# A hybrid encoder layer in split fp32: exchanging two loops of the product tile, passes and token blocks

## The chip, the core and the metric

The kernel runs on one core of a Trainium2 chip. The metric is the device time of one execution, in microseconds (us). Engines are named as the profile names them: PE is TensorE's matmul, PEld its weight load, DVE is VectorE, ACT is ScalarE, POOL is GpSimd, SP is SyncE, which only issues transfers here.

## What is computed

One layer for two groups of tokens, 1024 of a new stream and 32 of a running one, 1056 in all, with a model width of 1024 and a hidden width of 2816:

```python
n = rmsnorm(h, g_mix); z = n @ w_in
a_out, s_re, s_im = ssm_branch(z[..., :512], ...)      # scan over time, then two gated products
p_out, p_hist = pool_branch(z[..., 512:1024], ...)     # trailing means of 2, 4, 8, 16 tokens
merged = sigmoid(gate_ssm) * a_out + sigmoid(gate_pool) * p_out
h = h + merged @ w_out
n2 = rmsnorm(h, g_ffn)
h = h + (silu(n2 @ w_gate) * (n2 @ w_up)) @ w_down
y = rmsnorm(h, g_final)
```

Inputs, weights and results are fp32. The matrix products are the bulk of the work.

## The kernel before

Activations lie with channels on the 128 partitions and the 1056 tokens along the free dimension. Each large product is made of tiles of 128 output channels by all 1056 tokens. A tile occupies three PSUM banks, one for each block of 352 tokens (`BLK`); `bank_a` and `bank_b` are two such triples, and tiles alternate between them, so that DVE or ACT empties one triple while PE fills the other. `aux` is the remaining pair of banks.

The precision comes from a split of both operands: ACT copies a landed slab of weights (`stage`) to a rounded part `w_hi`, POOL writes the remainder to `w_lo`, and activations are split likewise (`x_hi`/`x_lo`, later `y_`, `hg_`, `f_`, `pl_`). A product is the sum of three passes: high times high, high weights times low activations, low weights times high activations. All operands of these passes have the type fp32r.

The function `tile` (from L447 on) writes the matmuls of one tile. It first waits until the triple has been emptied (`evac_done`), then goes over the contraction pieces (`terms`: 8 pieces of 128 channels for most tiles, 4 for the two products behind the scan, 2 in the product with `w_ffn_down`, 1 in the pooling product). For each piece it issues nine matmuls of 128 by 128 weights on 352 tokens at L461, three passes for three blocks. All go on adding into their bank; the first matmul of each bank clears it (`start`). One signal, `tile_done`, goes up with the tile's last matmul, and only then do DVE and ACT read the triple and does ACT overwrite the slab of weights. Every matmul call carries its own weight load; nothing in the program loads weights once for several matmuls.

The order of PE's work is the order of the program text. The very first slab has a loop of its own (L514), which the change doesn't touch. Other matmuls that are named later: L603 and L604, plain fp32, add two products into the same columns of one bank of `aux`; L693, plain fp32 transposes at the end, eight for a token tile, four to a bank.

Of the kernel before, what the change touches and what calls it, by code (L numbers as in the profile page):

```python
# [76 lines left out]
def hybrid_layer(nc, t_in, t_out):  # L77
    ctx = ExitStack()
    with ctx:
        def sb(name, shape, dt=F32, stack=ctx):  # L80
            return stack.enter_context(nc.sbuf_tensor(name, shape, dt))
# [15 lines left out]
        w_hi = sb("w_hi", [P, 2, SLAB], F32R)  # L97
        w_lo = sb("w_lo", [P, 2, SLAB], F32R)
# [349 lines left out]
        def _(pe):  # L448
            def tile(t, banks, slot, terms, hi, lo, ready=None, halfway=None):


                if not (isinstance(t, int) and t < 2):
                    pe.wait_ge(evac_done, t - 1)
                for i, (col, k) in enumerate(terms):
                    if halfway is not None and 2 * i == len(terms):
                        halfway()
                    if ready is not None:
                        pe.wait_ge(ready, k + 1)
                    for step, (w, x) in enumerate(((w_hi, hi), (w_hi, lo), (w_lo, hi))):
                        for b in range(3):  # L460
                            mm = pe.matmul(banks[:, b, 0:BLK], w[:, slot, col:col + P],  # L461
                                           x[:, k, b * BLK:(b + 1) * BLK],
                                           start=(i == 0 and step == 0), stop=(i == len(terms) - 1 and step == 2))
                mm.then_inc(tile_done, 1)
# [54 lines left out]
            for s in range(4):  # L519
                if s:  # L520
                    pe.wait_ge(lo_ready, s + 1)
                    tile(s, bank_b if s % 2 else bank_a, s % 2, ALL, x_hi, x_lo)
                if s == 0:
                    pe.wait_ge(prm_used, 2)
                    rstd_rows(1, diag)
# [23 lines left out]
            def pool_group(g, after_first=None):  # L549

                s0, t0 = 4 * g + S_POOL, 5 * g + T_POOL
                pe.wait_ge(lo_ready, s0 + 1)
                tile(t0, bank_a, 0, ALL, x_hi, x_lo)
                if after_first is not None:
                    after_first()
                pe.wait_ge(lo_ready, s0 + 2)
                tile(t0 + 1, bank_b, 1, ALL, x_hi, x_lo)
                pe.wait_ge(lo_ready, s0 + 3)
                tile(t0 + 2, bank_a, 0, ALL, x_hi, x_lo)
                pe.wait_ge(lo_ready, s0 + 4)  # L560
                pe.wait_ge(pooled_lo, g + 1)
                hi, lo = pl_hi[:, :].unsqueeze(1), pl_lo[:, :].unsqueeze(1)
                tile(t0 + 3, bank_b, 1, [(0, 0)], hi, lo)

                if not isinstance(g, int):
                    pe.wait_ge(np_evac, g)
                pe.transpose(aux[0:HIST, 0, 0:P], UP[:, SEQ:SEQ + HIST], ident[:, :])
                pe.transpose(aux[0:HIST, 0, P:2 * P], UP[:, T + HIST:T + 2 * HIST], ident[:, :]).then_inc(np_turned, 1)
                pe.wait_ge(evac_done, t0 + 4)
                tile(t0 + 4, bank_b, 1, [(P, 0)], hi, lo)  # L570
# [862 lines left out]
```

## Time and profile before

| What | Value |
| --- | --- |
| Median of three runs (lowest, highest) | 1383.84 us (1382.25 to 1385.69) |
| Span of the profiled execution | 1384.4 us |
| PE busy | 1334.2 us, 96% of the span |
| DVE busy | 681.9 us, 49% |
| ACT, POOL busy | 304.8 us and 307.8 us |
| Share of the closing chain on L461 | bank_a 39%, bank_b 38% |

No time outside the span is given for the profiled execution: its span, 1384.4 us, lies within the three runs, 0.6 us above their median, so the span is read as the execution's own time. A matmul's recorded length overlaps that of the next, so the rate of PE is read from the starts of its matmuls, or from the time that the chain gives for a whole tile, and not from the mean length of one.

### The profile page before, as it was taken

The numbers are of one execution on the slowest core, as the hardware profiler recorded it, in microseconds if no ns is written. First come the engines' busy times: TensorE is split into PE (matmuls) and PEld (weight loads), VectorE is DVE, ScalarE is ACT, GpSimd is POOL, SyncE is SP. The second block draws the span as 40 slices with busy tenths as digits, with TensorE's granted clock in tenths as the row PEclk, the third lists the DMA queues.
The fourth block names the chain that finished last, engine by engine and source line by source line (L and its number), as shares of the span: only waits on it lengthen the run. The fifth ranks groups of instructions, "written<-read, shape, count | busy, mean of one in ns | idle before, by whom it ended". The sixth has DMA issues, their size and how long they took to land.

```text
span 1384.4 us, 19221 instructions
## 1 busy us (share of the span) xinstructions
PE 1334.2 (96%) x8306; PEld 1320.3 (95%) x8306; DVE 681.9 (49%) x696; ACT 304.8 (22%) x325; POOL 307.8 (22%) x131
## 2 busy tenths in 40 slices
PE   6999699999999999999999999999999999999997
PEld 5988599999999999999999999999999999999996
DVE  5895279860546643324434343434343434343355
ACT  6112221142432222212111111111111111111124
POOL 6111121221222224412222222222222222211210
PEclk9999899999999999999999999999999999999998
DMA  8408641224303351111111111111111111111103
GB/s 258 112 16 145 96 113 66 80 74 101 131 25 92 107 182 40 44 43 46 47 45 45 45 45 45 45 45 43 42 40 42 44 45 45 45 45 46 46 16 126
DMA packets 134895, 95.64 MB, mean 69 GB/s; under 512 B 15165, under 2 KB 122973, under 8 KB 134858
## 3 DMA queue, kind: packets, MB, share of 16 engines
q1 hardware_dynamic: 134794, 95.10, 24.5%
q8 instruction: 26, 0.43, 0.1%
q14 instruction: 11, 0.09, 0.0%
q10 hardware_dynamic: 64, 0.02, 0.0%
HBM read 74.40 MB, written 17.43 MB: 66 GB/s over the span
## 4 chain that ended last, share of the span: by engine, by line
PE 81%; DVE 11%; issue 3%; SPq 2%; DMA 2%; POOL 0%; ACT 0%; DVEq 0%
PE bank_a L461 39%; PE bank_b L461 38%; DMA stage<-in_w_in 1%; DVE f_u L934 1%; DVE hT L934 1%; SPq L348 1%; PE aux L582 1%; DVE tmp_a L934 1%; DVE tmp_b L934 1%; SPq L354 1%; DVE sc_a L934 1%; SPq L322 1%; DVE S L934 1%; DVE pt L934 0%; DVE UT L934 0%
## 5 line engine op out<-in xcount | busy, mean ns | idle before, releaser
L891 POOL TENSOR_TENSOR w_lo<-stage,w_hi 128x1024 fp32r<-128x1024 f32 x110 | 260.8, 2371 | 996.3 <-ACT w_hi L705 996.3
L705 ACT ACTIVATE w_hi<-stage 128x1024 fp32r<-128x1024 f32 x110 | 114.0, 1037 | 797.4 <-PE bank_b L461 495.4
L461 PE MATMUL bank_b<-hg_hi,w_hi 128*128 128x352 f32 x528 | 114.8, 326 | 0.0
L461 PE MATMUL bank_b<-hg_lo,w_hi 128*128 128x352 f32 x528 | 114.7, 325 | 0.0
L461 PE MATMUL bank_a<-hg_lo,w_hi 128*128 128x352 f32 x528 | 114.2, 324 | 0.0
L461 PE MATMUL bank_a<-hg_hi,w_hi 128*128 128x352 f32 x528 | 113.8, 323 | 0.0
L461 PE MATMUL bank_b<-hg_hi,w_lo 128*128 128x352 f32 x528 | 113.8, 324 | 0.0
L461 PE MATMUL bank_a<-hg_hi,w_lo 128*128 128x352 f32 x528 | 113.2, 323 | 0.0
L934 DVE TENSOR_TENSOR hT<-bank_a,hT 128x1056 f32<-128x1056 f32 x48 | 60.2, 1255 | 80.6 <-PE bank_a L461 80.6
L934 DVE TENSOR_TENSOR hT<-bank_b,hT 128x1056 f32<-128x1056 f32 x48 | 60.4, 1258 | 76.2 <-PE bank_b L461 76.2
L934 DVE TENSOR_TENSOR f_u<-bank_b,rstd_row 128x1056 f32<-128x1056 f32 x22 | 27.7, 1257 | 142.6 <-PE bank_b L461 142.6
L461 PEld LDWEIGHTS bank_b<-hg_hi,w_lo 128*128 128x128 f32 x528 | 90.6, 189 | 0.0
L461 PEld LDWEIGHTS bank_b<-hg_hi,w_hi 128*128 128x128 f32 x528 | 90.3, 189 | 0.1
L461 PEld LDWEIGHTS bank_b<-hg_lo,w_hi 128*128 128x128 f32 x528 | 90.3, 188 | 0.0
L461 PEld LDWEIGHTS bank_a<-hg_hi,w_lo 128*128 128x128 f32 x528 | 90.1, 188 | 0.0
L461 PEld LDWEIGHTS bank_a<-hg_lo,w_hi 128*128 128x128 f32 x528 | 89.8, 188 | 0.0
L461 PEld LDWEIGHTS bank_a<-hg_hi,w_hi 128*128 128x128 f32 x528 | 89.8, 188 | 0.0
L461 PE MATMUL bank_a<-x_hi,w_hi 128*128 128x352 f32 x408 | 88.5, 325 | 0.8 <-ACT S L768 0.8
L461 PE MATMUL bank_a<-x_lo,w_hi 128*128 128x352 f32 x408 | 88.2, 324 | 0.0
L461 PE MATMUL bank_a<-x_hi,w_lo 128*128 128x352 f32 x408 | 87.6, 323 | 0.0
L934 DVE TENSOR_TENSOR f_g<-bank_a,rstd_row 128x1056 f32<-128x1056 f32 x22 | 27.7, 1257 | 112.6 <-PE bank_a L461 112.6
L461 PE MATMUL bank_b<-x_hi,w_hi 128*128 128x352 f32 x336 | 72.7, 324 | 0.7 <-ACT W L749 0.7
(262 smaller groups left out, 2355.8 us busy)
## 6 DMA issues: line engine op xcount, KB each, us to landing
stage<-in_w_in SPq DMA_DIRECT2D x24, 512.0 KB, 3.7
stage<-in_w_ffn_gate SPq DMA_DIRECT2D x22, 512.0 KB, 3.7
stage<-in_w_ffn_up SPq DMA_DIRECT2D x22, 512.0 KB, 3.6
stage<-in_w_ffn_down SPq DMA_DIRECT2D x22, 512.0 KB, 3.7
mp_scratch<-gate_t SPq DMA_DIRECT2D x8, 528.0 KB, 3.5
pool_t<-mp_scratch SPq DMA_DIRECT2D x8, 528.0 KB, 3.8
hT<-xt_scratch SPq DMA_DIRECT2D x8, 528.0 KB, 7.5
x_t<-in_x_prompt SPq DMA_DIRECT2D x8, 512.0 KB, 7.0
```

The source lines that it names most:

```text
L322: sp.dma_start(dst, src).then_inc(prm_in, 16)
L348: sp.dma_start(TO[16 * i:16 * i + 16, g2:G:2, 16 * j:P], K_sb[16 * g2:16 * g2 + 16, :, 0:P - 16 * j]).then_inc(to_in, 16)
L354: sp.dma_start(U[16 * i:16 * i + 16, :, :], u_dram[:, L - 1 - i, :].rearrange("(g h) c -> h g c", h=H)).then_inc(u_in, 16)
L461: mm = pe.matmul(banks[:, b, 0:BLK], w[:, slot, col:col + P], x[:, k, b * BLK:(b + 1) * BLK], start=(i == 0 and step == 0), stop=(i == len ...
L582: mm = pe.matmul(aux[64 * g2:64 * g2 + 64, (pr + 1) % 2, comp * NCG:(comp + 1) * NCG], W[:, comp, pr, 64 * g2:64 * g2 + 64], U[:, 2 * pr + ...
L705: act.activation(w_hi[:, slot, 0:cols], stage[:, slot, 0:cols], ACT.Copy).then_inc(hi_ready, 1)
L891: pool.tensor_tensor(w_lo[:, slot, 0:cols], stage[:, slot, 0:cols], w_hi[:, slot, 0:cols], ALU.subtract).then_inc(lo_ready, 1)
L934: return dve.tensor_tensor(out, a, b, op)
```

## The change

Of the two loops around the matmul call, the one over the three token blocks `b` becomes the outer and the one over the three passes `step` the inner. The same nine matmuls are issued for each piece, with the same operands, the same `start` and `stop` flags, and the same order of additions into each bank; the signal stays on the last.

```diff
-                    for step, (w, x) in enumerate(((w_hi, hi), (w_hi, lo), (w_lo, hi))):
-                        for b in range(3):
+                    for b in range(3):
+                        for step, (w, x) in enumerate(((w_hi, hi), (w_hi, lo), (w_lo, hi))):
                             mm = pe.matmul(banks[:, b, 0:BLK], w[:, slot, col:col + P],
                                            x[:, k, b * BLK:(b + 1) * BLK],
                                            start=(i == 0 and step == 0), stop=(i == len(terms) - 1 and step == 2))
```

Only PE's order differs; the rows of DVE, ACT, POOL and SP are the same in both programs. In the listings below, a row is one instruction or a run of alike ones (x3: three, one for each block), with its output and inputs.

PE, product with `w_ffn_down`, from the end of one output tile (`bank_a`) into the next (`bank_b`), before:

```order
866 L461 MATMUL bank_a<-f_lo,w_hi 128x352 x3
867 L461 MATMUL bank_a<-f_hi,w_lo 128x352 x3
868 L461 MATMUL bank_a<-f_hi,w_hi 128x352 x3
869 L461 MATMUL bank_a<-f_lo,w_hi 128x352 x3
870 L461 MATMUL bank_a<-f_hi,w_lo 128x352 x3
871 L453 REGISTER_ALU
872 L461 MATMUL bank_b<-f_hi,w_hi 128x352 [waits evac_done]
873 L461 MATMUL bank_b<-f_hi,w_hi 128x352 x2
```

The same place in the changed program:

```order
2059 L461 MATMUL bank_a<-f_lo,w_hi 128x352
2060 L461 MATMUL bank_a<-f_hi,w_lo 128x352
2061 L453 REGISTER_ALU
2062 L461 MATMUL bank_b<-f_hi,w_hi 128x352 [waits evac_done]
2063 L461 MATMUL bank_b<-f_lo,w_hi 128x352
2064 L461 MATMUL bank_b<-f_hi,w_lo 128x352
2065 L461 MATMUL bank_b<-f_hi,w_hi 128x352
```

What stood in runs of three, each on another bank of the triple, is now a sequence of single matmuls, three in a row on one bank with the operands hi/w_hi, lo/w_hi, hi/w_lo. The wait on `evac_done` still stands before the tile's first matmul.

PE, from the end of a tile on the gates into the first matmuls behind the scan (L603, L604), before:

```order
392 L461 MATMUL bank_b<-x_hi,w_hi 128x352 x3
393 L461 MATMUL bank_b<-x_lo,w_hi 128x352 x3
394 L461 MATMUL bank_b<-x_hi,w_lo 128x352 x3
395 L603 MATMUL aux<-U,TO 128x133 [waits to_in,np_evac,ca_stacked,s_stacked]
396 L604 MATMUL aux<-S_st,CA_st 128x133
397 L603 MATMUL aux<-U,TO 128x133
```

and in the changed program:

```order
929 L461 MATMUL bank_b<-x_hi,w_hi 128x352
930 L461 MATMUL bank_b<-x_lo,w_hi 128x352
931 L461 MATMUL bank_b<-x_hi,w_lo 128x352
932 L603 MATMUL aux<-U,TO 128x133 [waits to_in,np_evac,ca_stacked,s_stacked]
933 L604 MATMUL aux<-S_st,CA_st 128x133
934 L603 MATMUL aux<-U,TO 128x133
```

Here too the last piece's nine matmuls are regrouped by block; L603 and L604 and their waits stand as they did.

## Rows read from the trace of the kernel before

**Rows 1.** The page: span, PE's busy time, and PE's granted clock by slices.

```profile
span 1384.4 us, 19221 instructions
...
PE 1334.2 (96%) x8306; PEld 1320.3 (95%) x8306; DVE 681.9 (49%) x696; ACT 304.8 (22%) x325; POOL 307.8 (22%) x131
...
PEclk9999899999999999999999999999999999999998
```

**Rows 2.** The chain in order of time: shares, then start us, us, what.

```profile
205.06 11.59 PE bank_a L461 x72
...
361.67 11.63 PE bank_b L461 x72
...
647.09 11.64 PE bank_b L461 x72
...
676.51 2.91 PE bank_a L461 x18
```

**Rows 3.** Groups by line and form: count, then busy us, mean ns, idle before.

```profile
L461 PE MATMUL bank_b<-hg_hi,w_hi 128*128 128x352 f32 x528 | 114.8, 326 | 0.0
...
L461 PE MATMUL bank_a<-x_lo,w_hi 128*128 128x352 f32 x408 | 88.2, 324 | 0.0
...
L461 PE MATMUL bank_b<-x_lo,w_hi 128*128 128x352 f32 x336 | 72.8, 325 | 0.0
...
L461 PE MATMUL bank_b<-f_lo,w_hi 128*128 128x352 f32 x264 | 57.2, 325 | 0.0
...
L461 PE MATMUL bank_b<-y_lo,w_hi 128*128 128x352 f32 x96 | 20.8, 324 | 0.0
...
L461 PE MATMUL bank_b<-pl_lo,w_hi 128*128 128x352 f32 x24 | 5.6, 344 | 0.0
```

**Rows 4.** Line L461, weight loads: ns min/median/max, first and last start us.

```profile
L461 PEld LDWEIGHTS bank_a<-hg_hi,w_hi x528: 187/188/189, 582.6 to 1299.7; 128*128 128x128 f32 x176
...
L461 PEld LDWEIGHTS bank_a<-hg_lo,w_hi x528: 187/188/189, 583.1 to 1300.2; 128*128 128x128 f32 x176
...
L461 PEld LDWEIGHTS bank_a<-hg_hi,w_lo x528: 187/188/192, 583.6 to 1300.6; 128*128 128x128 f32 x176
```

**Rows 5.** Timeline, PE, inside a tile on gates: start us, us, what.

```profile
354.73 0.65 PE L461 MATMUL bank_a<-x_lo,w_hi 128*128 128x352 f32 x3
355.22 0.64 PE L461 MATMUL bank_a<-x_hi,w_lo 128*128 128x352 f32 x3
355.70 0.65 PE L461 MATMUL bank_a<-x_hi,w_hi 128*128 128x352 f32 x3
356.18 0.65 PE L461 MATMUL bank_a<-x_lo,w_hi 128*128 128x352 f32 x3
```

**Rows 6.** Timeline, PE, behind a wait, where the clock is at its lower level.

```profile
598.13 1.08 PE L461 MATMUL bank_b<-hg_hi,w_hi 128*128 128x352 f32 x3
599.01 1.08 PE L461 MATMUL bank_b<-hg_lo,w_hi 128*128 128x352 f32 x3
```

**Rows 7.** Timeline, PE, fp32 matmuls of L603 and L604 on one bank, then the next.

```profile
310.32 0.39 PE L603 MATMUL aux<-U,TO 128*128 128x133 f32 x2
310.55 0.39 PE L604 MATMUL aux<-S_st,CA_st 128*128 128x133 f32 x2
...
311.46 0.39 PE L604 MATMUL aux<-S_st,CA_st 128*128 128x133 f32 x2
311.68 0.39 PE L603 MATMUL aux<-U,TO 128*128 128x133 f32 x2
```

**Rows 8.** Timeline, PE, transposes at either clock; line L693, ns min/median/max.

```profile
1369.43 1.91 PE L693 MATMUL bank_b<-ident,hf 128*128 128x128 f32 x8
...
1373.74 1.04 PE L693 MATMUL bank_b<-ident,hf 128*128 128x128 f32 x8
...
L693 PE MATMUL bank_b<-ident,hf x24: 272/273/421, 1369.4 to 1377.1; 128*128 128x128 f32 x24
```

**Rows 9.** Busy time in one pass of the FFN loop: PE, PEld, DVE, ACT, POOL, clock.

```profile
682.00:752.00 70.00, 69.87 (x433) 69.58 (x433) 29.86 (x18) 10.61 (x10) 14.39 (x6) 1.00 0.16 45
```

## The prediction

> **What bounds the kernel now.** The page comes first. PE is busy for 1334.2 of 1384.4 us, and no other engine reaches half the span; the granted clock is at or near its full level in every slice [rows 1]. A busy share alone doesn't prove a bound, so the chain of work that ended last is read next. There whole tiles of L461 follow one another, a tile of 72 matmuls in 11.59 to 11.64 us, mostly 11.63, and one of 18 in 2.91 us [rows 2]. That gives the **pitch**, the time from one matmul's start to the next: 11.63 / 72 = 161.5 ns, 2.91 / 18 = 161.7 ns. (The mean length of one, 324 to 326 ns, is twice that, because neighbours overlap.)
>
> How many are there? By operand pair and triple of banks the groups by form count 528 six times (hg), 408 three times and 336 three times (x), 264 six times (f), 96 six times (y) and 24 three times (pl) [rows 3]: 3168 + 1224 + 1008 + 1584 + 576 + 72 = 7632. At 161.5 ns they take 1232.6 us, 89% of the span. The other 151.8 us (loading and turning the inputs, the scan's matmuls, waits, the end) hold no matmul that the change touches.
>
> Whether a change of the pitch reaches the end is read from the table of one pass of the FFN loop: in 70 us PE is busy 69.87, DVE 29.86, ACT 10.61, POOL 14.39 [rows 9]. So nothing would hide a slower matmul, and a faster one would be followed by all the others: one ns of pitch is 7.6 us of time. That makes this a question about a small number. A difference of 0.3% (4.15 us, about what a measurement of this kernel can tell from no change) is 4.15 / 7632 = 0.54 ns per matmul.
>
> **What the change leaves alone.** PE issues the same 7632 matmuls, each with its own load, and all other engines' rows are the same. The wait on an emptied triple stands ahead of the tile, as before, and `tile_done` rises with the last matmul, as before. Three consumers are queued behind that signal: DVE's or ACT's emptying, ACT's overwriting of a slab, and the transfer behind it. None of them can use that the first block is now complete six matmuls before the tile ends, since they wait for the tile: no gain there, and no loss. No wait is added and no transfer moves. These edits are costed at nothing because nothing of them is on any queue but PE's.
>
> **What the change moves.** Two things about neighbouring matmuls on PE change.
>
> *Banks.* Before, every matmul of a tile went to another bank than the one ahead of it. Now six of nine go on in the same bank: 7632 x 6/9 = 5088 new neighbours of that kind. No row of L461 shows such neighbours, so the price is bounded by the nearest ones. L603 and L604 add four fp32 matmuls into the same columns of one bank, three times over, before the bank changes [rows 7]. Six groups of two start between 310.32 and 311.46 us, five gaps, 228 ns a gap or 114 ns a matmul; the gap at which the bank changes (311.46 to 311.68) is 220 ns. So staying in a bank is not seen to cost more than a gap's rounding, 10 ns on two matmuls, and changing it is not seen to cost anything.
> The transposes of L693 bound it more tightly. Eight in 1.91 us at the lower clock are (1.91 - 0.421) / 7 = 212.7 ns apart, at the full clock (1.04 - 0.273) / 7 = 109.6 ns [rows 8]. Half of 212.7 is 106.4, so all that isn't streaming comes to 3.2 ns, in a chain with six of seven neighbours in one bank. Upper end for a same-bank neighbour: 3.2 ns; lower end: zero, or below it by what a bank change may cost today (the faster rival). I take zero, because the L603 rows, which accumulate as L461 does, run at the transposes' rate: 109.6 x 133/128 = 113.9 ns for 133 columns, against 114.
>
> *Weights.* Before, a piece used `w_hi` six times running and then `w_lo` three times: two loads in nine differed from the one ahead. Now the order is hi, hi, lo for each block: six in nine. That is 7632 x 4/9 = 3392 more loads that bring other weights. The trace shows no price. Of the loads in the group hg_lo/w_hi none brings other weights, of those in hg_hi/w_hi and hg_hi/w_lo one in three, and the medians are 188, 188 and 188 ns, the extremes 187 to 192 [rows 4]. The starts of runs of three lie 0.49, 0.48 and 0.48 us apart [rows 5]; the first two of these spans hold one load of other weights each, the last none. Upper end 10 ns per such load, by the rounding of these starts, or 34 us; lower end zero. I take zero, since the equal medians are the nearer row.
> Here a rule of the Trainium skill speaks against the change. On the page "TensorE: Matmul & The Clock Gate", in "Step-by-step: what each phase is for", it says that weights usually stay put for many matmuls, so that one load serves them. If PE kept weights that are already there, the change would break up runs of six and three into runs of two and one. The trace doesn't bear that out: each matmul has a load of its own, 528 beside 528 in each group.
>
> **The sum.** 7632 x 161.5 ns = 1232.6 us, plus 151.8 us left as they are, makes 1384.4 us in terms of the profiled execution, 1383.8 us in terms of the median. What remains is the pitch itself, which isn't quite one number: 11.59 / 72 = 161.0 ns and 11.64 / 72 = 161.7 ns in two tiles [rows 2]. If the new order settled throughout at one of these, the time would move by -3.8 or +1.5 us, to 1380 or 1385.3. Both are within 0.3%.
>
> **The rivals.**
>
> *Changing the bank is what costs today (faster).* The lower clock's rows put L461's matmuls 0.88 / 3 = 293.3 ns apart [rows 6], which is 352 columns at 1.2 GHz. At 2.4 GHz the columns alone would take 146.7 ns, and the pitch is 161.5: 14.8 ns are something else, while the transposes, mostly within one bank, carry only 3.2 ns. If the bank change were that something, 5088 fewer changes would save 5088 x 14.8 = 75 us: 1309 us. It would decide from 0.8 ns on (4.15 us / 5088).
> By the Trainium skill, the same page, "Back-to-back issue gap", a matmul of 352 columns at the full clock would follow its neighbour after an estimated 149.2 ns, 12.3 ns below what this trace shows, so the page too leaves room for a cause.
> Against it: the bank change at 311.68 us came no later than the other gaps; the extra time vanishes at the lower clock, as it would with any cause that works beside the columns; and the fast rows are of fp32, which takes twice the time for a column, so that a limit on operands coming in at the fp32r rate would not show in them. That last explanation is the likelier one, and the order of the loops doesn't touch it.
>
> *Staying in a bank costs (slower).* A matmul that adds to the bank its forerunner is still writing might have to wait. At the upper end of 3.2 ns, 5088 of them cost 16 us: 1400 us. It decides from 0.8 ns on. For it speaks only that L461 rotates in every row, so that the case is not shown at the fp32r rate; against it L603 and L604.
>
> *Changing the weights costs (slower).* At 10 ns for each of 3392 loads: 1418 us, deciding from 1.2 ns on. Loads are recorded at 188 ns, longer than the pitch, so they end after their matmul has begun; if loading other weights forbade that overlap, the price would be real. The equal medians speak against it.
>
> **How the numbers follow.** No measurable difference 0.76; the bank change as today's cost, in whole or in part, 0.12; staying in a bank 0.07; the weights 0.05. Forecast: 1384 us. The band of 0.3% runs from 1380 to 1388; to hold eight in ten the range takes in the small parts of the rivals on either side, down to 1378 (a bank change at 1.1 ns) and up to 1391 (a same-bank neighbour at 1.4 ns). Faster by over 0.3%: 0.12; within: 0.76; slower: 0.12.
>
> **What would show it.** In the changed profile, tiles of 72 on the chain should still take 11.59 to 11.64 us, and loads stay at 188 ns. If the banks matter, the matmuls that follow on the same bank (lo/w_hi and hi/w_lo) stand apart in their starts from those that open a block (hi/w_hi): closer together if the change of bank was the cost, wider if staying is. If the weights matter, the gap widens ahead of hi/w_lo and hi/w_hi, but not ahead of lo/w_hi. The forecast is wrong if the pitch in steady stretches differs from 161.5 by more than 0.54 ns, whatever the cause; a difference outside L461 would mean that something was moved that I don't see.

## The result, and the profile after

The changed kernel took 1376.07 us (median of four runs, 1375.67 to 1376.92), against 1384.63 us for the kernel before (median of four, 1382.25 to 1385.69): a ratio of 0.9944 with a 95% interval of 0.993 to 0.9958. That is faster by 0.56%, more than the 0.3% that a measurement can tell from no change, and 1.9 us below the low end of the predicted range.

The page of the changed kernel shows a span of 1373.9 us and the same instruction counts; DVE, ACT and the granted clock are as they were [rows 1]:

```profile
span 1373.9 us, 19221 instructions
...
PE 1319.9 (96%) x8306; PEld 1306.6 (95%) x8306; DVE 681.2 (50%) x696; ACT 304.9 (22%) x325; POOL 309.4 (23%) x131
...
PEclk9999899999999999999999999999999999999998
```

The chain of the changed kernel (start us, us, what) answers to [rows 2]. Of its 65 tiles of 72, 63 take 11.52 to 11.54 us; before, 63 of 65 took 11.59 to 11.64, most of them 11.63 or 11.64. The other two of each are longer.

```profile
226.51 11.52 PE bank_a L461 x72
...
359.24 11.52 PE bank_b L461 x72
...
509.42 11.52 PE bank_a L461 x72
...
700.30 11.52 PE bank_a L461 x72
```

11.52 / 72 = 160.0 ns of pitch, against 161.5 before: 1.5 ns on each of 7632 matmuls, some 11 us if all ran at the steady pitch. The span fell by 10.5 us, and L461's own busy time by 10.2 (first before, then after: window, its length, PE, PEld, clock, DMA share, GB/s):

```profile
0.00:1385.00 1385.00, 1240.32 (x7632) 1233.96 (x7632) 0.98 0.25 69
```

```profile
0.00:1385.00 1385.00, 1230.16 (x7632) 1223.80 (x7632) 0.98 0.25 69
```

So the gain lies where the change was made, in L461's own rate, and not in a wait. (PE as a whole was busy 14.3 us less. Of the rest 3.6 us are the opening's L486, L502 and L514, which the change doesn't touch. The granted clock there, over the first 100 us, was 0.95 and not 0.93, and PE waited the longer for DVE.) The loads are what they were [rows 4], although most now bring other weights than the load ahead:

```profile
L461 PEld LDWEIGHTS bank_a<-hg_hi,w_hi x528: 187/188/189, 578.2 to 1290.3; 128*128 128x128 f32 x176
L461 PEld LDWEIGHTS bank_a<-hg_lo,w_hi x528: 187/188/188, 578.4 to 1290.5; 128*128 128x128 f32 x176
L461 PEld LDWEIGHTS bank_a<-hg_hi,w_lo x528: 187/188/188, 578.5 to 1290.7; 128*128 128x128 f32 x176
```

The timeline of PE in a tile on the gates [rows 5] shows single matmuls now, one block after the other. To a hundredth of a us, no one kind of neighbour carries the gain: the starts are 0.15 to 0.17 us apart within a block and between blocks.

```profile
354.27 0.32 PE L461 MATMUL bank_a<-x_hi,w_hi 128*128 128x352 f32 x1
354.43 0.32 PE L461 MATMUL bank_a<-x_lo,w_hi 128*128 128x352 f32 x1
354.59 0.32 PE L461 MATMUL bank_a<-x_hi,w_lo 128*128 128x352 f32 x1
354.75 0.32 PE L461 MATMUL bank_a<-x_hi,w_hi 128*128 128x352 f32 x1
354.92 0.32 PE L461 MATMUL bank_a<-x_lo,w_hi 128*128 128x352 f32 x1
355.07 0.32 PE L461 MATMUL bank_a<-x_hi,w_lo 128*128 128x352 f32 x1
```

One pass of the FFN loop shows PE as full as before, with more matmuls in the same 70 us, 437 instead of 433 [rows 9]. PE stayed the bound and its stream became denser.

```profile
682.00:752.00 70.00, 69.85 (x437) 69.56 (x436) 29.85 (x18) 10.62 (x10) 14.39 (x6) 1.00 0.16 46
```

### The profile page after: what moved, and what is told of

Its sections match the earlier page's. It is cut to its first block, busy times and chain, and to the rows that moved or that the text cites. A ratio compares the mean times of both kernels' runs of the same rounds, so it can differ in the third digit from the quotient of the medians.

```text
span 1373.9 us, 19221 instructions
## 1 busy us (share of the span) xinstructions
PE 1319.9 (96%) x8306; PEld 1306.6 (95%) x8306; DVE 681.2 (50%) x696; ACT 304.9 (22%) x325; POOL 309.4 (23%) x131
## 4 chain that ended last, share of the span: by engine, by line
PE 80%; DVE 11%; issue 3%; SPq 2%; DMA 2%; POOL 0%; ACT 0%; DVEq 0%
PE bank_a L461 39%; PE bank_b L461 38%; DMA stage<-in_w_in 1%; DVE f_u L934 1%; DVE hT L934 1%; PE aux L582 1%; SPq L348 1%; DVE tmp_a L934 1%; DVE tmp_b L934 1%; SPq L354 1%; DVE sc_a L934 1%; SPq L322 1%; DVE S L934 1%; PE aux L603 0%; DVE UT L934 0%
## 5 line engine op out<-in xcount | busy, mean ns | idle before, releaser
L461 PE MATMUL bank_b<-hg_hi,w_lo 128*128 128x352 f32 x528 | 171.1, 324 | 0.0
L461 PE MATMUL bank_b<-hg_lo,w_hi 128*128 128x352 f32 x528 | 171.0, 324 | 0.0
L461 PE MATMUL bank_a<-hg_hi,w_lo 128*128 128x352 f32 x528 | 170.5, 323 | 0.0
L461 PE MATMUL bank_b<-hg_hi,w_hi 128*128 128x352 f32 x528 | 170.4, 323 | 0.0
L461 PE MATMUL bank_a<-hg_lo,w_hi 128*128 128x352 f32 x528 | 170.3, 323 | 0.0
L461 PE MATMUL bank_a<-hg_hi,w_hi 128*128 128x352 f32 x528 | 169.5, 321 | 0.0
L461 PE MATMUL bank_a<-x_hi,w_hi 128*128 128x352 f32 x408 | 131.8, 323 | 0.9 <-ACT S L768 0.9
L461 PE MATMUL bank_a<-x_hi,w_lo 128*128 128x352 f32 x408 | 132.1, 324 | 0.0
L461 PE MATMUL bank_a<-x_lo,w_hi 128*128 128x352 f32 x408 | 132.0, 324 | 0.0
L461 PE MATMUL bank_b<-x_hi,w_hi 128*128 128x352 f32 x336 | 108.1, 322 | 0.7 <-ACT W L749 0.7
L461 PE MATMUL bank_b<-x_hi,w_lo 128*128 128x352 f32 x336 | 108.5, 323 | 0.0
L461 PE MATMUL bank_b<-x_lo,w_hi 128*128 128x352 f32 x336 | 108.4, 322 | 0.0
L461 PEld LDWEIGHTS bank_b<-hg_hi,w_lo 128*128 128x128 f32 x528 | 99.8, 189 | 0.0
L461 PEld LDWEIGHTS bank_b<-hg_lo,w_hi 128*128 128x128 f32 x528 | 99.7, 189 | 0.0
L461 PEld LDWEIGHTS bank_b<-hg_hi,w_hi 128*128 128x128 f32 x528 | 99.7, 189 | 0.1
L461 PEld LDWEIGHTS bank_a<-hg_hi,w_lo 128*128 128x128 f32 x528 | 99.2, 188 | 0.0
L461 PEld LDWEIGHTS bank_a<-hg_lo,w_hi 128*128 128x128 f32 x528 | 99.1, 188 | 0.0
L461 PEld LDWEIGHTS bank_a<-hg_hi,w_hi 128*128 128x128 f32 x528 | 99.1, 188 | 0.0
```

## The experiments

The change touches three things at once: which bank follows which, which weights follow which, and where in memory the moving operand (the 352 columns of activations) of one matmul starts relative to the next. The pitch in steady tiles, 72 matmuls on the chain, is the measure in all that follows. It can be read from a single profile: in the trace of before a tile takes 11.59 to 11.64 us [rows 2], mostly 11.63, and the two kernels differ by 0.11. A tile on x is one whose moving operand is `x_hi` and `x_lo`, a tile on hg one with `hg_hi` and `hg_lo`. Over all steady tiles of 72 on x, and over all on hg, the median pitch of a kernel agrees with the tile that is shown to about 0.1 ns; only in e17_runs5 do the tiles on hg run from 159.3 to 160.1 ns. A kernel for which no ratio is given ran once, and only its pitch is used. Of each edit only the lines that matter are shown.

### Banks or operands

Two kernels separate the bank from the operands. In `e1_banks` the operands come as before and the banks as in the changed kernel:

```diff
-  mm = pe.matmul(banks[:, b, 0:BLK], w[:, slot, col:col + P], x[:, k, b * BLK:(b + 1) * BLK],
-                 start=(i == 0 and step == 0), stop=(i == len(terms) - 1 and step == 2))
+  mm = pe.matmul(banks[:, step, 0:BLK], w[:, slot, col:col + P], x[:, k, b * BLK:(b + 1) * BLK],
+                 start=(i == 0 and b == 0), stop=(i == len(terms) - 1 and b == 2))
```

> Operands in the order of before, banks as in the changed kernel: the matmul's output goes to the bank numbered by the pass, not by the token block, so that three matmuls in a row stay in one bank (the products of different blocks are mixed; the output is not the layer's). If the banks are the cause: pitch in steady tiles 160.0 ns (72 matmuls in 11.52 us), span near 1374. If the order of the moving operands or of the weights is the cause: 161.5 ns (11.63 us), span near 1384.

`e2_operands` is the same edit made to the changed kernel.

> The complement: operands in the order of the changed kernel, but the output bank is numbered by the pass, so that every matmul goes to another bank, as before (blocks are mixed; the output is not the layer's). Banks: 161.5 ns, 11.63 us for 72, span near 1384. Operands or weights: 160.0 ns, 11.52 us, span near 1374.

The chain of e1_banks, then that of e2_operands:

```profile
512.72 11.63 PE bank_a L461 x72
```

```profile
509.56 11.52 PE bank_a L461 x72
```

Their times against before: 0.9994 (0.9984 to 1.0003) and 0.9927 (0.991 to 0.9943). The bank has no part in it: with the changed kernel's banks nothing is gained, and without them everything.

### Weights, blocks, and where a block starts

`e3_pairs` is an order between the two: for the high weights, each block takes its high and low activations; then the low weights go over the blocks.

```diff
-  for step, (w, x) in enumerate(((w_hi, hi), (w_hi, lo), (w_lo, hi))):
-      for b in range(3):
+  for step, (w, xs) in enumerate(((w_hi, (hi, lo)), (w_lo, (hi,)))):
+      for b in range(3):
+          for x in xs:
```

> An order between the two: with the high weights each block takes its high and its low activations, then the low weights go over the three blocks. Weights change twice in nine as before; the bank, and with it the block, changes six times in nine (before nine, changed kernel three). Weights: 161.5 ns. Banks or blocks, with an equal price for every change ((161.5 - 160.0) x 9/6 = 2.2 ns each): 160.7 ns, 11.57 us for 72, span near 1379.

`e6_one_weight` uses the high weights in all three passes, so that other weights come once in nine matmuls instead of twice:

```diff
-  mm = pe.matmul(banks[:, b, 0:BLK], w[:, slot, col:col + P],
+  mm = pe.matmul(banks[:, b, 0:BLK], w_hi[:, slot, col:col + P],
```

> The order of before with the high weights in all three passes (the low weights are left out of the products, the output is not the layer's). Moving operands alone are the cause: 161.5 ns, as before. If the price is in the pairing of a weight load with a moving operand: another pitch, between 159.6 and 161.5 ns.

`e5_reverse` runs the blocks backward (`for b in (2, 1, 0)` in the kernel before).

> The kernel before with the blocks in the order 2, 1, 0; same sums. The moving operand still changes its block at every matmul, but no longer starts where the one ahead ended (before: seven of nine do, inside a piece and into the next). Theory 'contiguous starts cost': near 160.0 ns, 11.52 us for 72 matmuls, span near 1374. Theory 'every change of block (of the start address) costs': 161.5 ns, span near 1384.

`e4_block0` and `e7_aligned` leave loops, banks and weights of before alone and change only where the moving operand starts:

```diff
-  x[:, k, b * BLK:(b + 1) * BLK],
+  x[:, k, 0:BLK],                      # e4_block0
+  x[:, k, b * 256:b * 256 + BLK],      # e7_aligned
```

> The order of before with its rotation of banks, but every matmul reads token block 0 of its piece, so that the moving operand's address stays for three matmuls (blocks 1 and 2 are left out, the output is not the layer's). Banks or weights: 161.5 ns, 11.63 us for 72. Moving address: 160.0 ns or at least another value than 161.5.

> The order of before, but the three blocks start at columns 0, 256 and 512 instead of 0, 352 and 704, so that all starts within a piece lie on the same multiple of 1024 bytes and none starts where another ended (blocks overlap and the last columns are left out, the output is not the layer's). Theory 'the start's offset within a line of the memory, as it differs between neighbours, costs': about 160 ns or the 159.6 of the run on block 0. Theory 'every change of block costs': 161.5 ns. Contiguous starts: 160 ns.

The chains of e3_pairs, e6_one_weight, e5_reverse, e4_block0 and e7_aligned, in this order:

```profile
512.94 11.60 PE bank_a L462 x72
```

```profile
512.98 11.63 PE bank_a L461 x72
```

```profile
512.31 11.63 PE bank_a L461 x72
```

```profile
508.81 11.49 PE bank_a L461 x72
```

```profile
510.34 11.49 PE bank_a L461 x72
```

With fewer changes of weights, or with the blocks reversed, the pitch stays at 161.5 ns: neither the low weights nor contiguous reading are the cause. The mixed order lies between (161.1 ns; an equal price for each change of block had asked for 160.7). The telling run is e7_aligned: it changes its block at every matmul, just as before does, and yet needs only 11.49 us (159.6 ns), because its blocks start 1024 bytes apart. The blocks of the kernel itself start 352 columns, 1408 bytes, apart. So it is not the change of block that costs, but the place that the new block starts at.

### Which part of the address

1408 bytes are eleven steps of 128, and a piece of 1056 columns is 33 of them: starts fall on either the first or the second half of 256 bytes, and from block to block, and from piece to piece, the half changes. Call the half the *place*. Before, the places in a piece are 0 1 0, 0 1 0, 0 1 0, and 1 0 1 three times in the next piece. In the changed kernel they are 0 0 0, 1 1 1, 0 0 0, and then 1 1 1, 0 0 0, 1 1 1.

`e11_step256` puts the blocks of before 1280 bytes apart (`b * 320`), `e12_step64` 1344 bytes (`b * 336`).

> The order of before with blocks that start at columns 0, 320 and 640, that is 1280 bytes apart, an odd multiple of 256 bytes (blocks overlap, the last columns are left out; the output is not the layer's). Place within 256 bytes: one change in nine, 159.64 ns. Place within 512 bytes: seven in nine, 161.5 ns.

> The order of before with blocks that start at columns 0, 336 and 672, 1344 bytes apart, an odd multiple of 64 bytes (blocks overlap, the last columns are left out; the output is not the layer's). If any change of the place within 256 bytes costs the same: about 161.5 ns; if only the 128-byte half counts: fewer changes, between 159.6 and 161.1 ns; if starts off a 128-byte step cost by themselves: above 161.5 ns.

`e9_swap` is the changed kernel with `for b in (0, 2, 1)`, so that the place stays for nine matmuls. `e10_parity` does all blocks of one place first, then those of the other. `e8_block_outermost` makes the block the outermost of the three loops.

```diff
+  order = sorted(((i, b) for i in range(len(terms)) for b in range(3)), key=lambda at: (at[0] + at[1]) % 2)          # e10_parity
+  order = [(i, b, step) for b in range(3) for i in range(len(terms)) for step in range(3)]                           # e8_block_outermost
```

> The changed kernel with the blocks in the order 0, 2, 1; same sums. Blocks 0 and 2 start an even number of 128-byte steps into the piece, block 1 an odd one, and a piece is an odd number long, so the start's place within 256 bytes now changes once in nine matmuls (changed kernel three times, before seven times). Theory 'place within 256 bytes': 159.64 ns, 11.49 us for 72, 3 us below the changed kernel. Theory 'place within 512 bytes': three changes in nine as in the changed kernel, 160.0 ns, 11.52 us.

> All blocks of a tile that start at an even place first, then all at an odd one (two changes in a tile of 72, but for the two tiles that wait piece by piece); same sums. Place within 256 bytes: below 159.64 ns, about 159.3 by a straight line through one, five and seven changes in nine, so about 5 us below the changed kernel. Place within 512 bytes: 160.0 ns or more.

> The same sums with the block outermost of the three loops (block, piece, pass), except in the two tiles that wait piece by piece for their activations. The start address stays for three matmuls and then moves on by a piece (4224 bytes). If what counts is how often the start moves on by a block: none does, so the 159.6 ns of the run on block 0, 11.49 us for 72, span near 1371, 3 us below the changed kernel. If the change of piece costs as a change of block does: 160.0 ns, the changed kernel's time.

The chains of e11_step256, e12_step64, e9_swap, e10_parity and e8_block_outermost, in this order:

```profile
521.78 11.52 PE bank_b L461 x72
...
699.37 11.49 PE bank_a L461 x72
```

```profile
511.58 11.55 PE bank_a L461 x72
```

```profile
522.23 11.49 PE bank_b L461 x72
```

```profile
510.71 11.52 PE bank_a L468 x72
```

```profile
520.52 11.53 PE bank_b L466 x72
```

Blocks 1280 bytes apart need 159.6 ns on hg, as those 1024 bytes apart do, and 160.0 on x, though these starts differ by half of 512 bytes; 161.5 was expected if the place within 512 counted. So what counts, but for 0.4 ns on x, is the place within 256. Starts that differ by 64 bytes too lie between (160.4 ns). The swap of two blocks brings the 11.49 us that were expected of it (ratio to before 0.9923, 0.9906 to 0.994). It has the loops of the changed kernel, with other weights at six of nine loads and three matmuls in a row on one bank; e7_aligned has the loops of before, with other weights at two of nine and a rotation of banks. Both need 159.6 ns on x. So neither the changes of weights, nor the order of the passes, nor the banks count beside the place; this shows more about the weights than e6_one_weight could. But e10_parity, with two changes of place in 72, runs at 160.0 ns and not at the 159.3 of a straight line through the number of changes. It took 0.9929 (0.9912 to 0.9945) of before. e8_block_outermost missed the 11.49 us it was given for not moving on by blocks; it took 0.995 (0.9933 to 0.9967).

### How the place acts

If a straight line was wrong, was it the number of changes at all? Two kernels keep the changed kernel's loops and move only the pass with the low activations, by 32 columns (128 bytes) or 64 (256 bytes):

```diff
+  off = (-32 if b == 2 else 32) * (step == 1)      # e13_flip128; 64 in e14_flip256
   mm = pe.matmul(banks[:, b, 0:BLK], w[:, slot, col:col + P],
-                 x[:, k, b * BLK:(b + 1) * BLK],
+                 x[:, k, b * BLK + off:(b + 1) * BLK + off],
```

> The changed kernel, loops, banks and weights as they are, but the pass with the low activations reads 32 columns (128 bytes) further on (further back in block 2; its products are of the wrong tokens, the output is not the layer's). The place within 256 bytes now changes at all nine matmuls of a piece instead of three. If the place alone makes the difference: 161.5 ns or above, 11.63 us or more for 72, although the loops are those of the changed kernel. If it is the order of blocks that counts: 160.0 ns, 11.52 us.

> The same with 64 columns (256 bytes) in place of 32 (output likewise not the layer's): the place within 256 bytes changes three times in nine, as in the changed kernel. Place within 256 bytes: 160.0 ns, 11.52 us for 72. If any shift against the neighbour costs: as with 32 columns.

Both chains show 11.52 us, e13_flip128 first:

```profile
512.62 11.52 PE bank_a L462 x72
```

```profile
521.80 11.52 PE bank_b L462 x72
```

e14_flip256 came as expected, and the expectation of e13_flip128 from the place failed: a place that changes at *every* matmul is as quick as one that changes at every third. So the number of changes is not the price. The other alternative on record, that the order of blocks counts, fits these two runs, but not e7_aligned and e11_step256, which keep the order of blocks of before and lose its 161.5 ns. A second theory, that runs of an even number of starts at one place cost, was tried with runs of fixed length in the loops of before:

```diff
+  place = (9 * i + 3 * step + b) // 2 % 2          # e15_runs2; // 4 in e16_runs4, // 5 in e17_runs5
+  at = b * BLK + (0 if place == (k + b) % 2 else -32 if b == 2 else 32)
-  x[:, k, b * BLK:(b + 1) * BLK],
+  x[:, k, at:at + BLK],
```

> Loops, banks and weights of the kernel before; each start is moved by 32 columns (128 bytes) where needed, so that the place within 256 bytes stays for two matmuls and then changes, throughout a tile (products of the wrong tokens, the output is not the layer's). Theory 'runs of an even number of starts at one place cost 6.7 ns each, odd ones nothing' (before: four even runs in 18 matmuls, 26.7 ns above 18 x 160): 160 + 6.7/2 = 163.3 ns, 11.76 us for 72. Theory 'number of changes' (4.5 in nine, between the kernel with three and the one with five): 160.0 to 161.1 ns.

> The same with runs of four. Even runs: 160 + 6.7/4 = 161.7 ns, 11.64 us for 72. Number of changes (2.25 in nine): about 159.9 ns, 11.51 us.

> The same with runs of five, all odd also over the tiles' edges. Even runs: 160.0 ns or a little below, 11.52 us for 72. Number of changes (1.8 in nine): about 159.8 ns; a price for any departure from three, or one growing toward runs of four: 161 ns or more.

The chains of e15_runs2 (a tile on x, and one on hg), e16_runs4 and e17_runs5 (two tiles on hg):

```profile
513.14 11.64 PE bank_a L463 x72
...
703.71 11.58 PE bank_a L463 x72
```

```profile
511.31 11.46 PE bank_a L463 x72
...
699.75 11.46 PE bank_a L463 x72
```

```profile
690.83 11.53 PE bank_b L463 x72
702.35 11.47 PE bank_a L463 x72
```

Runs of two cost (161.7 ns), but runs of four are the quickest of all (159.2 ns), so the theory of even runs falls as well. These three kernels have the same loops, banks and weights and columns moved by the same 32; only the length of the runs differs, and with it the pitch, by 2.5 ns. That blocks overlap is not what helps in the quick kernels: they overlap in e15_runs2 too, and in e9_swap they don't. With e7_aligned and e11_step256, that shows the starts of the moving operand, by their place within 256 bytes, as the cause, and leaves the law open.

The traces keep the starts to the nanosecond, and there one sees more than the chain's tiles tell. Over the 43 whole tiles on hg, these are the shares of the gaps between the starts of neighbouring matmuls:

| Kernel | 157 ns or less | 163 ns or more | Pitch, ns |
| --- | --- | --- | --- |
| e10_parity, place changes twice in 72 | 2% | under 1% | 160.0 |
| before | 1% | 30% | 161.5 |
| after | 17% | 5% | 160.0 |
| e16_runs4 | 25% | under 1% | 159.2 |

While the place stays, gaps of 158 to 162 ns average 160.0. Changes of place bring both shorter and longer gaps, often one or two matmuls behind the change itself. In the changed kernel they cancel; before, the long ones prevail, and with runs of four the short ones. So a change of place has no price of its own.

The last run asks whether the best run length helps the layer itself. `e18_runs45` reads no column elsewhere, but orders two pieces at a time so that five starts at one place are followed by four at the other, four, and five:

```diff
+  even, odd = ([(j, b, step) for j in (i, i + 1) for b in range(3) if (j + b) % 2 == p for step in range(3)] for p in range(2))
+  order += even[:5] + odd[:4] + even[5:] + odd[4:]
```

> The same sums in an order that never reads elsewhere than before: over two pieces, five starts at the one place, four at the other, four, five (the pooling product and the two tiles that wait piece by piece: blocks 0, 2, 1). If runs of four and more gain 3.3 ns at each change, as runs of four (159.17 ns) and of nine (159.64 ns) did: 160 - 4 x 3.33/18 = 159.26 ns, 11.47 us for 72, some 5.6 us below the changed kernel in the span, near 1368. If that gain came with the moved columns of that run and not with the run's length: 160.0 ns and the changed kernel's time.

```profile
520.58 11.51 PE bank_b L472 x72
...
699.65 11.49 PE bank_a L472 x72
```

Only a part of the expected gain came, 159.9 ns on x and 159.6 on hg instead of 159.3. Its time is 0.994 (0.9927 to 0.9954) of before, not to be told from the changed kernel. In total time, no order that computes the layer beats the changed kernel by more than the intervals allow; e9_swap has the lowest ratio.

## Why the prediction was wrong, point by point

**The bound** was read rightly. L461 on PE is the path, and 0.54 ns a matmul is what can be measured. Nothing hid the change of 1.5 ns: L461's busy time fell by 10.2 us, and the span by 10.5.

**The edits costed at nothing** (tile edges, waits, other queues) are not seen to cost anything: the counts are the same, the clock and the other engines' busy times differ little, and the saving lies in the tiles.

**The list of what moves was incomplete; this is the step that failed.** "Two things about neighbouring matmuls on PE change", it said: banks and weights. There is a third, the address at which the moving operand of one matmul starts relative to the next, and it was the only one that moved the pitch: it was put at nothing because it wasn't on the list, and it measured -1.5 ns a matmul. Loads were rightly costed at zero (e9_swap beside e7_aligned: 159.6 ns on x with other weights at six loads in nine and at two), and so was staying in a bank (e1_banks, e2_operands).

**The bound on the sum followed from that gap.** The pitch was allowed to move by -0.5 to +0.2 ns, by the spread of two tiles of the old order [rows 2], and the 0.12 for a faster kernel stood on the bank alone. It moved by -1.5. Tiles that all issue one order can't bound another order.

**The faster rival** had the right sign and the wrong cause. It named the bank, and e1_banks shows that cause to be empty. The remark against it, that a limit on the incoming operands is not touched by the order of the loops, was half right, and the wrong half decided: 1.5 of the 14.8 ns beyond the columns' own time do lie on the operands' side, and the order does touch them, since it sets which start follows which. The rest, 12.5 ns even at the lowest pitch seen, is in every kernel tried, and no run shows its cause.

**The two slower rivals** are refuted by the same runs: nothing that can be seen is paid for staying in a bank, nor for changing weights.

**The reading of the trace's own time** was a second, smaller error. The changed kernel's profiled execution took 1375.67 us for a span of 1373.9, so 1.8 us lie outside the span. By that, the span of 1384.4 belonged to an execution of about 1386.2 us, slower than all three runs that were shown, and not to one at their median. This is why the spans differ by 10.5 us and the medians only by 8.6. Two kernels with the pitch of before show the same: e1_banks and e5_reverse have spans of 1381.6 and 1381.1 us at 11.63 us a tile, so some 3 us of a single span are not the pitch.

## What to carry to other kernels

When a loop exchange leaves the set of instructions alone, list for each operand of the tightest engine what follows what: output bank, stationary operand, and the start address of the moving operand. In a kernel of thousands of equal matmuls, one ns of pitch is worth looking for; read it from the time of whole tiles, and test it with one profile per arrangement, one property at a time. Blocks whose starts lie a multiple of 256 bytes apart (in e11_step256, 320 columns instead of 352) gave 159.6 to 160.0 ns even in the strict rotation of the kernel before; those blocks overlap, so that kernel doesn't compute the layer.

## What the runs showed of the hardware

For fp32r matmuls of 352 columns at the full clock, the pitch depends on where the moving operand's start lies within 256 bytes, relative to the starts before it. It lay between 159.2 and 161.7 ns. These are the pitches seen, from tiles of 72 on the chain:

| Starts at one place in a row | Kernel | Pitch, ns |
| --- | --- | --- |
| 1 | e13_flip128 | 160.0 |
| 1, 1, 2, 1, 2, 1, 1 | before, e1_banks, e5_reverse, e6_one_weight | 161.5 |
| 2 | e15_runs2 | 161.7 on x, 160.8 on hg |
| 2, 2, 3, 1, 1 | e3_pairs | 161.1 |
| 3 | after, e2_operands, e14_flip256 | 160.0 |
| 3, with two of 6 in a tile | e8_block_outermost | 160.1 |
| 4 | e16_runs4 | 159.2 |
| 5, 4, 4, 5 | e18_runs45 | 159.9 on x, 159.6 on hg |
| 5 | e17_runs5 | 160.1 and 159.3 on hg |
| 9 | e9_swap, e4_block0, e7_aligned | 159.6 |
| 9, by blocks 1280 bytes apart | e11_step256 | 160.0 on x, 159.6 on hg |
| 36 | e10_parity | 160.0 |
| blocks 1344 bytes apart, four places | e12_step64 | 160.4 |

Per change of place, these amount to +3.3 ns with runs of two on x (1.67 x 2), -3.3 with fours (0.83 x 4), about -3.2 with nines (0.36 x 9, by the 159.64 ns that the starts in the tiles give), and none with ones and threes. What makes a change cost in one rhythm and pay in another stays open. The runs don't show it, and neither the number of changes nor the parity of the runs accounts for it. By the program's layout hg starts an odd number of 128-byte steps behind x, so that the same pattern falls on the other half there; no run tests whether this is why x and hg differ in some rows. Not tried, either, was a layout that pads the blocks so that all start a multiple of 256 bytes apart in the layer itself.
